# Trunk steps and expert choices laid out anew beside row reads in a two-group diffusion backbone step

## The chip, the cores and the metric

The kernel runs on one core of one Trainium2 chip. The metric is device time in microseconds (us), the median of several runs. TensorE (PE) multiplies matrices, VectorE (DVE) and ScalarE (ACT) compute on elements, GpSimd (POOL) issues the indirect reads (gathers) here, and SyncE (SP) issues all other DMAs. All engines run on their own and meet at semaphores; each works through its instructions in the order of the program.

## The reference

Two groups of tokens, 128 context tokens and 512 latent tokens, pass through two layers with shared weights of 1024 columns. A layer mixes tokens by a gated linear recurrence (8 heads, forward and backward) and by latent attention (8 heads), then each token reads 128 experts out of 16384.

```python
def trunk_layer(x, cond, l, P, lb, ctx):
    shift1, scale1, gate1, shift2, scale2, gate2 = jnp.split(silu(cond) @ w_ada[l] + b_ada[l], 6)
    h = rmsnorm(x, norm_mix[l]) * (1 + scale1) + shift1
    hq, hff, hfb, hi, hgt, cq, ckv_raw, kpe = split(h @ w_in[l])
    o_f, S_f = chunk_gla(q, logf_f, v_in, S0_f)              # recurrence forward
    o_b, S_b = chunk_gla(q[:, ::-1], logf_b[:, ::-1], v_in[:, ::-1], S0_b)
    o = rmsnorm(o_f + o_b[:, ::-1]) * silu(hgt)
    attn = attend(q_nope, q_pe, k_nope, k_pe, v_att)         # keys and values from ckv @ wkvb
    x = x + gate1 * (concatenate([o, attn]) @ w_out[l])
    h2 = rmsnorm(x, norm_ffn[l]) * (1 + scale2) + shift2
    return x + gate2 * peer(h2, peer_wq[l], peer_keys[l], peer_u[l], peer_v[l])

def peer(xb, w_q, sub_keys, u, v):     # per block of 128 tokens, 8 heads
    v1, i1 = top_k(q1 @ k1, 16); v2, i2 = top_k(q2 @ k2, 16)
    best_s, idx = top_k(v1 + v2 over the 256 pairs, 16)
    act = gelu(xb . u[idx])
    return sum((softmax(best_s) * act) * v[idx])
```

The latent group of a layer reads a cached context and a recurrent state; the context group of each layer returns its own.

## The kernel before

**Passes, tiles and units.** A pass is a group in a layer: passes 0 to 3 are context and latents of layer 0, context and latents of layer 1, with 1, 4, 1 and 4 tiles of 128 tokens. Each tile is one unit of expert work, ten in all: unit 0 is pass 0, units 1 to 4 are pass 1, unit 5 is pass 2, units 6 to 9 are pass 3. A unit reads 128 u rows and 128 v rows for each of its 128 tokens; one gather brings 128 rows of 4 KB, one to a partition, into one of the ten places (GR = 10) of a ring. In this text one gather is called a row, because it is one row per partition. VectorE takes a dot product with each u row (step "u", two rows in a step). TensorE sums the v rows, weighted (step "v", two rows in a step, so 64 steps of either kind in a unit). Between the two stands "gelu", and "fin" adds the unit to x.

**Trunk steps** of a pass, with the tiles of weights that they stream from HBM in pieces of 512 KB through a ring of three places: "norm" (x normalised, transposed, scaled and shifted), "inp" (26 tiles of w_in, each for all token tiles of its batch), "small" (cached context and state), "fgate" (forget gates), "hg" (the scan: nine steps a token tile, each a product on TensorE and a doubling on VectorE), "hgS" (state sums over tiles), "hgfin" (output norm of the recurrence, before with the part that comes from the state), "latn" (norm of the latents, rotation), "latT", "kn", "va" (transposed latents, keys, values), then for a token tile "q", "sc", "pv" (queries, scores, values of the eight attention heads), "outp" (8 tiles of w_out), "norm", "wq" (16 tiles of w_q), "score" (products with the sub-keys). "topk" is the choice of the experts of one head, on VectorE; eight of them and "soft" are a unit's choice. "ada" are the 48 modulation tiles of a layer, 96 in all.

**The order.** `plan()` (L97) writes one list, PLAN, and every engine walks through it and emits its part of each step. `spread(a, b)` (L115) merges two lists so that both reach the end together, by costs written beside the steps. Each u stage and each v stage of a unit has trunk steps of a later tile spread beside it (`beside_u`, `beside_v`); `after` holds steps that stand alone between units: keys, attention and queries of unit 1 and its choice after unit 0, the choice of unit 6 after unit 5. Semaphore values come from `raises` and `tally`, so they follow the list.

**Gathers.** GpSimd issues them in the order of the list as soon as the head is chosen (u rows: semaphore "eh", one a head) or the transposed indices are there (v rows), and the place in the ring is free.

**Buffers that several steps share.** `hT` holds the normalised, transposed input of the projections; parts of the same memory are the scan's `Asb` (columns 3072 to 4096) and `Uc` (0 to 2048), the transposed latents, `mT`, and the weight rows of the latent norms, `qrow` and `kvrow`. `wkvb` holds the weights of keys and values, then the sub-keys (`keysT`); during scans it holds operands, as `wqb` does. `lat` holds the latents, then attention probabilities, then the sub-key scores. The last pass is projected in two batches, tiles 0 to 2 and tile 3, since tile 3 waits for the unit before.

## Time and profile before

| | |
|---|---|
| time, median of 3 runs | 5008.91 us (5006.93 to 5011.45) |
| profiled execution, its own time | 5006.78 us |
| span from first to last instruction | 5004.5 us |
| mean granted TensorE clock | 0.806 |
| busy: PE, DVE, ACT, POOL | 3174.2, 2901.0, 582.1, 2810.7 us |
| DMA | 1610.48 MB, mean 322 GB/s |
| of it the gathers | 1342.34 MB |

No engine is busy for more than two thirds of the span, and the DMA engines moved 418 GB/s in the best slices but 322 in the mean. So the table does not say what bounds the kernel; each stretch has to be looked at by itself. Of a windows row the reader should take the length of the stretch, the busy time of the engines and the DMA rate together.

### The profile page before, as it was taken

How to read it: one execution, taken by the hardware profiler on the slowest of the kernel's cores; microseconds unless marked ns; L12 is line 12 of the kernel's file. 1: busy time of each engine (PE TensorE's matmuls, PEld its weight loads, DVE VectorE, ACT ScalarE, POOL GpSimd, SP SyncE). 2: the span in 40 equal slices, each digit the busy share in tenths (PEclk: the TensorE clock that was granted, in tenths of full speed). 3: DMA queues.
4: the chain of work that ended last, by engine and by line, in shares of the span. 5: the costliest groups of instructions: out<-in, count | busy, mean ns of one | idle time of the engine just before them, and what ended most of it. 6: DMA issues, size and time to landing. Idle time of an engine off the chain costs nothing. (4 is left out here: it accounts for less than half of the span.)

```text
span 5004.5 us, 51288 instructions
## 1 busy us (share of the span) xinstructions
PE 3174.2 (63%) x18926; PEld 1961.4 (39%) x18926; DVE 2901.0 (58%) x7102; ACT 582.1 (12%) x1275; POOL 2810.7 (56%) x2565
## 2 busy tenths in 40 slices
PE   6746987735676576568467955784557657657136
PEld 5542834524424423525333753343431441441001
DVE  1348675178547647673873469514874774784750
ACT  2201012201001001101111011220100100100000
POOL 0006672017667667755875644331667767767776
PEclk9677997766896797789689976897579779679569
DMA  6447894239999999989998976674799999999999
GB/s 222 158 143 266 360 357 168 71 119 355 410 419 341 407 419 353 385 357 376 362 405 346 376 296 194 223 256 160 265 403 417 345 418 418 339 419 418 350 406 371
DMA packets 447494, 1610.48 MB, mean 322 GB/s; under 512 B 55312, under 2 KB 57744, under 8 KB 445584
## 3 DMA queue, kind: packets, MB, share of 16 engines
q0 software_dynamic: 368640, 1342.34, 69.6%
q1 hardware_dynamic: 78608, 264.88, 14.3%
q8 instruction: 152, 2.49, 0.2%
q14 instruction: 94, 0.77, 0.0%
HBM read 1603.58 MB, written 3.44 MB: 321 GB/s over the span
## 5 line engine op out<-in xcount | busy, mean ns | idle before, releaser
L571 POOL DMA_INDIRECT ring<-in_peer_u,eidx x1280 | 1577.8, 1233 | 1389.9 <-DVE eidx L1394 619.9
L1418 DVE CUSTOM_DVE_ANT_0 ring<-ring,h 128x1024 f32<-128x1024 f32 x1280 | 1532.3, 1224 | 341.0 <-DMA ring<-in_peer_u,eidx 332.8
L571 POOL DMA_INDIRECT ring<-in_peer_v,eidxT x1280 | 1232.6, 963 | 781.3 <-PE acc L861 456.2
L861 PE MATMUL acc<-ring,wz 128*32 128x512 f32 x5120 | 1175.5, 616 | 295.5 <-DMA ring<-in_peer_v,eidxT 285.0
L861 PEld LDWEIGHTS acc<-ring,wz 128*32 128x32 f32 x5120 | 274.3, 111 | 1037.4 <-issue 963.2
L814 PE MATMUL pp<-hT,wring 128*128 128x128 f32 x2560 | 358.1, 303 | 110.6 <-DMA wring<-in_w_q 104.1
L814 PEld LDWEIGHTS pp<-hT,wring 128*128 128x128 f32 x2560 | 337.0, 215 | 138.7 <-DMA wring<-in_w_q 114.5
L613 PE MATMUL tb<-ident,lat 128*128 128x128 f32 (+1 forms) x412 | 103.3, 400 | 354.4 <-DVE lat L1400 269.8
L784 PE MATMUL tb<-U,lat 128*128 128x64 f32 x672 | 150.0, 398 | 232.9 <-ACT lat L901 232.9
L654 PE MATMUL pp<-wring,hT 128*128 128x128 f32 (+1 forms) x2240 | 266.6, 281 | 20.8 <-DMA wring<-in_w_in 15.8
L654 PEld LDWEIGHTS pp<-wring,hT 128*128 128x128 f32 x2240 | 260.7, 197 | 35.2 <-DMA wring<-in_w_in 23.7
L648 PE MATMUL pp<-hT,wring 128*128 128x128 f32 (+2 forms) x960 | 228.7, 399 | 20.0 <-DMA wring<-in_w_in 13.4
L784 PEld LDWEIGHTS tb<-U,lat 128*128 128x128 f32 x672 | 135.5, 300 | 262.4 <-ACT lat L901 262.4
L1433 DVE TENSOR_TENSOR acc<-acc,gate 128x512 f32<-128x512 f32 x10 | 7.0, 700 | 382.9 <-ACT gate L901 382.9
L613 PEld LDWEIGHTS tb<-ident,lat 128*128 128x128 f32 (+1 forms) x412 | 78.2, 212 | 375.2 <-DVE lat L1400 272.1
L808 PE MATMUL pp<-wring,hT 128*128 128x128 f32 x1280 | 179.8, 307 | 59.0 <-DMA wring<-in_w_out 51.7
L808 PEld LDWEIGHTS pp<-wring,hT 128*128 128x128 f32 x1280 | 172.3, 220 | 69.1 <-DMA wring<-in_w_out 56.8
L613 PE MATMUL tb<-ident,gl 128*128 128x128 f32 x10 | 4.7, 475 | 296.8 <-DVE gl L1425 296.8
L648 PEld LDWEIGHTS pp<-hT,wring 128*128 128x128 f32 x960 | 147.5, 205 | 110.4 <-issue 60.7
L1455 DVE TENSOR_TENSOR mods<-pp,bada 128x2 f32<-128x2 f32 x96 | 15.3, 160 | 260.2 <-PE pp L831 254.0
L769 PE MATMUL pp<-U,GT 96*128 96x128 f32 (+1 forms) x288 | 156.2, 694 | 6.3 <-ACT GT L901 6.3
L613 PE MATMUL tb<-ident,xn 128*128 128x128 f32 x160 | 37.6, 412 | 193.1 <-DVE xn L1147 193.1
...
## 6 DMA issues: line engine op xcount, KB each, us to landing
...
wring<-in_w_in SPq DMA_DIRECT2D x125, 512.0 KB, 6.6
...
ring<-in_peer_u,eidx POOLq DMA_INDIRECT x1280, 7.2
ring<-in_peer_v,eidxT POOLq DMA_INDIRECT x1280, 7.2
...
```

Of the source, the lines that this page charges most:

```text
L571: pool.indirect_dma_start(ring[:, n % GR, :], None, A[table], bass.IndirectOffsetOnAxis(ap=rows, axis=0),).then_inc(s_g[n % GR], 16)
L613: ins = nc.tensor.transpose(tb[0:m, n % 2, i * P:(i + 1) * P], piece, ident[:, :])
L648: ins = nc.tensor.matmul(out[:, 0:n], wt[:, c, :], hT[:, c, t0 * P:t1 * P], start=(c == 0), stop=(c == KC - 1))
L654: ins = nc.tensor.matmul(out[:, (t - t0) * P:(t - t0) * P + m], hT[:, c, t * P:(t + 1) * P], wt[:, c, 0:m], start=(c == 0), stop=(c == KC ...
L769: ins = nc.tensor.matmul(b[:, k0:k0 + kn], QT[0:DQ, hh, :], kT[0:DQ, hh, k0:k0 + kn], start=True, stop=True)
L784: ins = nc.tensor.matmul(tb[:, bank, 256:256 + DK], PT[:, hi, a, :], vatt[:, a, hh * DK:(hh + 1) * DK], start=(a == 0), stop=(a == kt_n - 1))
L808: project_chunk(i, "id", lambda out, w, m, c: nc.tensor.matmul(out, m, w, start=(c == 0), stop=(c == KC - 1)))
L814: project_chunk(i, "ia", lambda out, w, m, c: nc.tensor.matmul(out, w, m, start=(c == 0), stop=(c == KC - 1)))
L861: ins = nc.tensor.matmul(acc[32 * q:32 * q + 32, half * 512:(half + 1) * 512], wz[:, at:at + 32], row[:, half * 512:(half + 1) * 512], sta ...
L1418: v.tensor_tensor_reduce(rows, rows, h2[:, u % 2, :], 1.0, 0.0, ALU.mult, ALU.add, dot[:, n:n + 1])\
L1433: v.tensor_tensor(acc[:, 0:512], acc[:, 0:512], gate[:, :], ALU.mult).then_inc(C["rb"], 1)
L1455: v.tensor_tensor(mods[:, l, col, :], pp[:, (n + i) % 2, 0:2], bada[:, l, col:col + 1].to_broadcast([P, 2]), ALU.add).then_inc(C["id"], 1)
```

## The change

It writes the plan anew and adapts what hangs on the order.

- **Choice and read.** For units 0, 1 and 6, `chosen_and_read` sets two heads of the choice first and then puts the u steps of each head between the following heads. The dots of the last two heads come after.
- **Moved steps.** 24 of the modulation tiles of layer 0 move from beside the scan to beside keys and attention. Three norms more and w_in tiles of unit 1's pass stand beside choice and u0, the last six w_in tiles, forget gate and latents in v0. Attention and "queries" (outp, norm, wq, score) of a tile may stand in different stages: queries of units 2 and 7 stand in v1 and v6, two attentions in u2, pass 2's norm, projections and scan in v2, its keys and attention in u3, its queries and choice in v3. Pass 3's projections stand in u4, its scans in v4, the fourth tile's in u5, its keys, first attention and queries in v5.
- **Latents earlier.** "latn" stands after the forget gate and ahead of the scans. Its weight rows are loaded at a step of their own ("rows"), as wkvb and wqb are ("wb") and the sub-keys ("keys", five loads for four).
- **State part and output norm apart.** "hgo" adds the part from the state, "hgfin" stands after "va".
- **Four fifths.** The steps beside the v steps are placed at 0.8 of their place, so that they all come within the first four fifths of a unit's v rows.
- **Buffers and waits.** The fourth tile's input has its own place `hT1`, `qrow` and `kvrow` move to columns 2048 on; ScalarE waits for "hg" ahead of its copy of the queries, for "hg" and "cn" ahead of the gate row, and VectorE's norm of the fourth tile of pass 3 waits for the scan of the third.

```diff
--- before.py
+++ after.py
@@ -71,13 +71,19 @@
     return out
 
 
+def norms(p, b):
+
+    return [(("norm", p, t, 0), 8) for t in range(*BATCHES[p][b])]
+
+
 def projections(p, b, lo=0, hi=N_IN):
 
     t0, t1 = BATCHES[p][b]
-    out = [(("norm", p, t, 0), 8) for t in range(t0, t1)] if lo == 0 else []
-    out += [(("inp", p, b, j), 2 * max(1, (t1 - t0) * 0.9)) for j in range(lo, hi)]
+    out = [(("inp", p, b, j), 2 * max(1, (t1 - t0) * 0.9)) for j in range(lo, hi)]
     if hi == N_IN:
-        out += ([(("small", p), 0)] if b == 0 else []) + [(("fgate", p, b), 4)]
+        out.append((("fgate", p, b), 4))
+        out += [(("small", p), 0)] if b == 0 else []
+        out += [(("rows", p), 0), (("latn", p), 3 + 3 * NT[p])] if b == len(BATCHES[p]) - 1 else []
     return out
@@ -88,20 +94,27 @@
 
 def keys_values(p):
 
-    nt, big = NT[p], 3.5 if PASSES[p][0] else 1
-    out = [(("hgS", p), 5)] if PASSES[p][0] else []
-    out += [(("hgfin", p, t), 4) for t in range(nt)]
-    return out + [(("latn", p), 3 + 3 * nt), (("latT", p), 3 * nt), (("kn", p), 10 * big), (("va", p), 4 * big)]
-
-
-def tile(p, t):
+    nt, g = NT[p], PASSES[p][0]
+    out = [(("wb", p), 0)]
+    if g:
+        out += [(("hgS", p), 5)] + [(("hgo", p, t), 2) for t in range(nt)]
+    out += [(("latT", p), 3 * nt), (("kn", p), 20 if g else 6), (("va", p), 9 if g else 2)]
+    return out + [(("hgfin", p, t), 4) for t in range(nt)]
+
+
+def attention(p, t):
 
     out = [(("q", p, t), 8), (("sc", p, t, 0), 2)]
     for hh in range(H):
         if hh + 1 < H:
             out.append((("sc", p, t, hh + 1), 3))
         out.append((("pv", p, t, hh), 4))
-    out += [(("outp", p, t, i), 5) for i in range(N_OUT // WCH)] + [(("norm", p, t, 1), 10)]
+    return out
+
+
+def queries(p, t):
+
+    out = [(("outp", p, t, i), 5) for i in range(N_OUT // WCH)] + [(("norm", p, t, 1), 10)]
     return out + [(("wq", p, t, i), 5) for i in range(N_WQ // WCH)] + [(("score", p, t), 6)]
@@ -111,7 +124,7 @@
     return [(("topk", u, hh), 7.5) for hh in range(H)] + [(("soft", u), 2)]
 
 
-def spread(a, b):
+def spread(a, b, until=1.0):
 
     def placed(steps):
         total, at, out = sum(us for _, us in steps), 0.0, []
@@ -120,37 +133,61 @@
             at += us
         return out
 
-    both = sorted([(x, 0, i, step) for i, (x, step) in enumerate(placed(a))]
-                  + [(x, 1, i, step) for i, (x, step) in enumerate(placed(b))])
-    return [step for _, _, _, step in both]
+    merged = sorted([(x, 0, i, step) for i, (x, step) in enumerate(placed(a))]
+                  + [(x * until, 1, i, step) for i, (x, step) in enumerate(placed(b))])
+    return [step for _, _, _, step in merged]
+
+
+def spread_pairs(a, b):
+
+    return [(step, 3) for step in spread(a, b)]
+
+
+def chosen_and_read(p, t, beside):
+
+    u = U0[p] + t
+    heads = choice(p, t)
+    share = TOPK // CU
+    out = [heads[0], heads[1]]
+    for hh in range(2, H):
+        out += [(("u", u, c), 2.6) for c in range((hh - 2) * share, (hh - 1) * share)] + [heads[hh]]
+    return spread(out + [heads[H]], beside), [(("u", u, c), 1) for c in range((H - 2) * share, NCU)]
 
 
 def plan():
 
-    first, last = modulations(0, 0, 2 * SECT), modulations(0, 2 * SECT, N_ADA)
-    out = [step for step, _ in first + projections(0, 0)]
-    out += spread(scans(0, 0, 1), last)
-    out += [step for step, _ in keys_values(0) + tile(0, 0) + choice(0, 0)]
-    beside_u = {0: projections(1, 0), 4: keys_values(2) + tile(2, 0),
-                5: projections(3, 0, 13) + projections(3, 1) + scans(3, 0, 2)}
-    beside_v = {0: scans(1, 0, 4), 4: choice(2, 0) + projections(3, 0, 0, 13),
-                5: scans(3, 2, 4) + keys_values(3) + tile(3, 0)}
-    after = {0: keys_values(1) + tile(1, 0) + choice(1, 0), 5: choice(3, 0)}
-    for p in (1, 3):
-        for t in range(1, NT[p]):
-            beside_u[U0[p] + t - 1] = tile(p, t)
-            beside_v[U0[p] + t - 1] = choice(p, t)
-    beside_v[1] = spread(beside_v[1], modulations(1, 0, N_ADA // 2))
-    beside_v[2] = spread(beside_v[2], modulations(1, N_ADA // 2, N_ADA))
-    beside_v[1], beside_v[2] = [[(step, 4) for step in beside_v[u]] for u in (1, 2)]
-    beside_v[3] += projections(2, 0) + scans(2, 0, 1)
-    beside_v[NU - 1] = [(("y", u), 3) for u in range(NU - 5, NU - 1)]
+    def alone(steps):
+        return [step for step, _ in steps]
+
+    out = alone(modulations(0, 0, 2 * SECT) + norms(0, 0) + projections(0, 0))
+    out += spread(scans(0, 0, 1), modulations(0, 2 * SECT, 3 * SECT))
+    out += spread(keys_values(0) + attention(0, 0), modulations(0, 3 * SECT, N_ADA))
+    out += alone([(("keys", 0), 0)] + queries(0, 0))
+    entry = {0: (0, 0, norms(1, 0) + projections(1, 0, 0, 16)), 1: (1, 0, []), 6: (3, 0, [])}
+    ahead = {1: keys_values(1) + attention(1, 0) + [(("keys", 1), 0)] + queries(1, 0)}
+    beside_u = {0: projections(1, 0, 16, 20), 1: attention(1, 1),
+                2: attention(1, 2) + attention(1, 3) + queries(1, 2),
+                3: keys_values(2) + attention(2, 0) + [(("keys", 1), 0)] + queries(1, 3),
+                4: norms(3, 0) + projections(3, 0),
+                5: norms(3, 1) + projections(3, 1) + scans(3, 3, 4) + keys_values(3)[:6],
+                6: attention(3, 1), 7: attention(3, 2) + queries(3, 2), 8: attention(3, 3) + queries(3, 3)}
+    beside_v = {0: projections(1, 0, 20) + scans(1, 0, 4),
+                1: queries(1, 1) + spread_pairs(choice(1, 1), modulations(1, 0, N_ADA // 2)),
+                2: modulations(1, N_ADA // 2, N_ADA) + choice(1, 2) + norms(2, 0) + projections(2, 0) + scans(2, 0, 1),
+                3: choice(1, 3) + [(("keys", 2), 0)] + queries(2, 0) + choice(2, 0),
+                4: scans(3, 0, 3), 5: keys_values(3)[6:] + attention(3, 0) + [(("keys", 3), 0)] + queries(3, 0),
+                6: queries(3, 1) + choice(3, 1), 7: choice(3, 2), 8: choice(3, 3),
+                9: [(("y", u), 3) for u in range(NU - 5, NU - 1)]}
     for u in range(NU):
-        out += spread([(("u", u, c), 1) for c in range(NCU)], beside_u.get(u, []))
+        out += alone(ahead.get(u, []))
+        rest = [(("u", u, c), 1) for c in range(NCU)]
+        if u in entry:
+            steps, rest = chosen_and_read(*entry[u])
+            out += steps
+        out += spread(rest, beside_u.get(u, []))
         out.append(("gelu", u))
-        out += spread([(("v", u, c), 1) for c in range(NCV)], beside_v.get(u, []))
+        out += spread([(("v", u, c), 1) for c in range(NCV)], beside_v[u], 0.8)
         out.append(("fin", u))
-        out += [step for step, _ in after.get(u, [])]
     return out + [("y", NU - 1)]
...
@@ -511,33 +558,34 @@
                 if name == "small":
                     p, = a
                     g, l = PASSES[p]
-                    if p:
+                    if g:
                         sp.wait_ge(C["it"], after(("score", p - 1, NT[p - 1] - 1), "it"))
                         sp.wait_ge(C["tk"], U0[p])
                         sp.wait_ge(C["tp"], after(("soft", U0[p] - 1), "tp"))
-                    if g:
                         sp.dma_start(ckv[:, 0, :], A["cache_ckv"][l]).then_inc(s_sw, 16)
                         sp.dma_start(kpe[:, 0, :], A["cache_kpe"][l]).then_inc(s_sw, 16)
                         sp.dma_start(S[:, :, :, :], A["state"][l]).then_inc(s_sw, 16)
-                elif name == "latn":
+                elif name == "rows":
+                    p, = a
+                    sp.wait_ge(C["it"], after(("inp", p, len(BATCHES[p]) - 1, N_IN - 1), "it"))
+                    sp.dma_start(qrow[:, :], A["qrow"][PASSES[p][1]]).then_inc(s_row, 16)
+                    sp.dma_start(kvrow[:, :], A["kvrow"][PASSES[p][1]]).then_inc(s_row, 16)
+                elif name == "wb":
                     p, = a
                     g, l = PASSES[p]
                     sp.wait_ge(C["it"], after(("hg", p, NT[p] - 1, LV - 1), "it"))
-                    sp.dma_start(qrow[:, :], A["qrow"][l]).then_inc(s_row, 16)
-                    sp.dma_start(kvrow[:, :], A["kvrow"][l]).then_inc(s_row, 16)
                     sp.dma_start(wkvb[:, :, :], A["wkvb"][l]).then_inc(s_wb, 16)
                     sp.dma_start(wqb[:, :, :], A["wqb"][l]).then_inc(s_wb, 16)
-                    if g:
-                        continue
-                    sp.wait_ge(C["ia"], after(("hg", p, 0, LV - 1), "ia"))
-                    sp.dma_start(O["state"][l], Uc[:, :, 0, :].rearrange("p d (g n) -> p d g n", n=DK)).then_inc(s_Sst, 16)
-                    sp.wait_ge(C["cn"], before(k, "cn") + 1)
-                    sp.dma_start(O["ckv"][l], ckv[:, 0, :]).then_inc(s_out, 16)
-                    sp.dma_start(O["kpe"][l], kpe[:, 0, :]).then_inc(s_out, 16)
-                elif name == "va":
-                    p = a[0]
-                    sp.wait_ge(C["it"], before(k + 1, "it"))
-                    sp.dma_start(keysT, A["keys"][PASSES[p][1]]).then_inc(s_keys, 16)
+                    if not g:
+                        sp.wait_ge(C["ia"], after(("hg", p, 0, LV - 1), "ia"))
+                        sp.dma_start(O["state"][l], Uc[:, :, 0, :].rearrange("p d (g n) -> p d g n", n=DK))\
+                            .then_inc(s_Sst, 16)
+                        sp.wait_ge(C["cn"], after(("latn", p), "cn"))
+                        sp.dma_start(O["ckv"][l], ckv[:, 0, :]).then_inc(s_out, 16)
+                        sp.dma_start(O["kpe"][l], kpe[:, 0, :]).then_inc(s_out, 16)
+                elif name == "keys":
+                    sp.wait_ge(C["it"], before(k, "it"))
+                    sp.dma_start(keysT, A["keys"][PASSES[a[0]][1]]).then_inc(s_keys, 16)
                 elif name == "y":
                     i = a[0] - (NU - 5)
                     if i == 0:
...
@@ -1019,6 +1069,7 @@
 
             def queries(k, p, t):
                 b = got_pair(before(k, "it"))
+                act.wait_ge(C["hg"], before(k, "hg"))
                 copy(qn.rearrange("p (a n) -> p a n", a=2), b.rearrange("p (a n) -> p a n", a=2)[:, :, 0:QL])\
                     .then_inc(C["ia"], 1)
                 for i in range(2):
@@ -1050,6 +1101,8 @@
                 for i in range(2):
                     copy(mT[:, 4 * i:4 * i + 4, :], got_t(before(k, "tp") + i)).then_inc(C["te"], 1)
                 act.wait_ge(C["td"], before(k, "td"))
+                act.wait_ge(C["hg"], before(k, "hg"))
+                act.wait_ge(C["cn"], before(k, "cn"))
                 copy(xn[:, :], got_pair(before(k, "it"))).then_inc(C["ia"], 1)
 
             def peer_queries(k, p, t, step):
@@ -1143,6 +1196,8 @@
                 g = PASSES[p][0]
                 if before(k, "tp"):
                     dve.wait_ge(C["tp"], before(k, "tp"))
+                if not which and t == BATCHES[p][-1][0] > 0:
+                    dve.wait_ge(C["it"], after(("hg", p, t - 1, LV - 1), "it"))
                 rms(k, x[:, g + t, :], xn[:, :], st, D)
                 v.tensor_scalar(xn[:, :], x[:, g + t, :], st[:, 3:4], None, ALU.mult).then_inc(C["xn"], 1)
...
@@ -1246,6 +1301,15 @@
                 ins.then_inc(C["S"], 1)
                 dve.wait_ge(C["S"], before(k, "S") + 1)
 
+            def from_state(k, p, t):
+
+                n = before(k, "it")
+                dve.wait_ge(C["it"], n + 1)
+                src = pp[:, n % 2, :].rearrange("p (e m) -> p e m", e=2)[:, :, 0:256]
+                dst = o[:, t, :].rearrange("p (g e n) -> p e g n", e=2, n=DK)
+                v.tensor_tensor(dst, src.rearrange("p e (g n) -> p e g n", n=DK), dst, ALU.add).then_inc(C["id"], 1)
+                dve.wait_ge(C["id"], before(k, "id") + 1)
+
             def out_norm(k, p, t):
 
                 l = PASSES[p][1]
@@ -1253,13 +1317,6 @@
                     dve.wait_ge(C["tp"], before(k, "tp"))
                 if t == 0:
                     dve.wait_ge(C["ia"], after(("hg", p, NT[p] - 1, LV - 1), "ia"))
-                if PASSES[p][0]:
-                    n = before(k, "it")
-                    dve.wait_ge(C["it"], n + 1)
-                    src = pp[:, n % 2, :].rearrange("p (e m) -> p e m", e=2)[:, :, 0:256]
-                    dst = o[:, t, :].rearrange("p (g e n) -> p e g n", e=2, n=DK)
-                    v.tensor_tensor(dst, src.rearrange("p e (g n) -> p e g n", n=DK), dst, ALU.add).then_inc(C["id"], 1)
-                    dve.wait_ge(C["id"], before(k, "id") + 1)
                 ov = o[:, t, :].rearrange("p (h n) -> p h n", n=DK)
                 sq = xn[:, 0:512].rearrange("p (h n) -> p h n", n=DK)
                 link(v.tensor_tensor(sq, ov, ov, ALU.mult))
...
```

## Rows read from the trace of the kernel before

**Rows 1.** The page, part 5: TensorE on the v rows.

```profile
L861 PE MATMUL acc<-ring,wz 128*32 128x512 f32 x5120 | 1175.5, 616 | 295.5 <-DMA ring<-in_peer_v,eidxT 285.0
```

**Rows 2.** Table of stages (windows); the first line names the columns.

```profile
core 0: us, PE busy (x) PEld busy (x) DVE busy (x) ACT busy (x) POOL busy (x), PEclk, DMA share, GB/s
399.00:631.00 232.00, 195.65 (x1121) 146.70 (x1121) 170.43 (x287) 33.34 (x68) 155.41 (x128) 0.88 0.87 338
631.00:804.00 173.00, 160.05 (x1312) 73.69 (x1312) 122.58 (x216) 34.70 (x69) 119.14 (x119) 0.99 0.94 365
804.00:1030.00 226.00, 159.48 (x887) 123.07 (x883) 52.95 (x143) 48.00 (x90) 0.00 (x0) 0.74 0.24 79
1030.00:1109.00 79.00, 1.35 (x3) 0.94 (x4) 72.57 (x302) 2.18 (x4) 9.61 (x10) 0.53 0.18 67
1109.00:1322.00 213.00, 118.83 (x627) 100.73 (x625) 168.55 (x308) 27.39 (x55) 154.41 (x127) 0.71 0.95 358
1322.00:1513.00 191.00, 140.96 (x948) 51.45 (x948) 77.34 (x331) 10.41 (x37) 120.15 (x128) 0.99 1.03 418
2141.00:2364.00 223.00, 181.04 (x1141) 89.77 (x1142) 109.23 (x371) 25.99 (x66) 123.80 (x129) 0.93 0.93 360
2364.00:2586.00 222.00, 96.67 (x574) 84.91 (x573) 171.99 (x316) 29.29 (x66) 164.06 (x129) 0.70 0.98 380
2586.00:2791.00 205.00, 169.66 (x778) 67.53 (x778) 80.21 (x317) 21.49 (x54) 121.96 (x127) 0.94 0.94 365
2791.00:2973.00 182.00, 137.10 (x1068) 132.82 (x1064) 111.32 (x191) 22.72 (x54) 104.47 (x84) 0.88 0.91 353
2973.00:3091.00 118.00, 46.28 (x370) 41.87 (x370) 113.27 (x201) 18.87 (x33) 59.78 (x44) 0.53 0.61 188
3091.00:3436.00 345.00, 279.91 (x1812) 156.11 (x1812) 111.06 (x248) 65.38 (x126) 118.44 (x121) 0.89 0.68 237
3520.00:3735.00 215.00, 119.78 (x628) 101.14 (x626) 168.80 (x309) 27.29 (x55) 158.85 (x126) 0.69 0.94 353
3735.00:3896.00 161.00, 123.37 (x514) 29.95 (x514) 73.99 (x305) 4.19 (x13) 119.18 (x126) 0.98 1.02 418
3896.00:5004.50 1108.50, 620.51 (x2863) 300.73 (x2861) 666.21 (x1518) 73.63 (x161) 814.35 (x762) 0.80 0.98 387
```

**Rows 3.** Timeline of VectorE, unit 1: start us, us, instruction.

```profile
1109.26 1.23 DVE L1418 CUSTOM_DVE_ANT_0 ring<-ring,h 128x1024 f32<-128x1024 f32 x1
...
1110.41 1.22 DVE L1418 CUSTOM_DVE_ANT_0 ring<-ring,h 128x1024 f32<-128x1024 f32 x1
```

**Rows 4.** Timeline of TensorE in v3: soft step, then two scan steps.

```profile
2219.24 0.47 PE L613 MATMUL tb<-ident,lat 128*128 128x128 f32 x1 [17.64 <-DVE lat L1400]
...
2345.61 1.16 PE L677 MATMUL pp<-wqb 64*128 64x128 f32 x16 [1.27 <-DVE wqb L1192]
...
2349.88 1.16 PE L677 MATMUL pp<-wqb 64*128 64x128 f32 x16 [0.59 <-DVE wqb L1192]
```

**Rows 5.** Windows of trunk steps, three alone, two in v5.

```profile
850.00:889.00 39.00, 34.41 (x114) 16.25 (x114) 0.00 (x0) 17.51 (x27) 0.00 (x0) 0.87 0.00 0
889.00:955.00 66.00, 49.82 (x185) 36.30 (x184) 12.74 (x44) 15.71 (x36) 0.00 (x0) 0.62 0.10 40
955.00:1030.00 75.00, 58.61 (x443) 54.64 (x442) 4.75 (x7) 11.26 (x19) 0.00 (x0) 0.90 0.55 168
3214.00:3338.00 124.00, 108.30 (x484) 48.67 (x484) 12.71 (x45) 34.47 (x66) 44.95 (x48) 0.90 0.63 224
3338.00:3435.00 97.00, 82.89 (x574) 59.09 (x574) 4.76 (x7) 11.30 (x20) 20.97 (x22) 0.95 0.72 253
```

**Rows 6.** Windows inside v3: choice, norm, projections.

```profile
2141.00:2220.00 79.00, 47.75 (x198) 11.93 (x202) 72.76 (x301) 3.05 (x9) 47.58 (x50) 0.87 0.90 365
2220.00:2230.00 10.00, 8.25 (x42) 2.92 (x35) 3.21 (x8) 4.61 (x12) 3.83 (x4) 0.56 0.45 145
2230.00:2318.00 88.00, 87.07 (x576) 55.26 (x574) 0.00 (x0) 9.74 (x29) 40.56 (x44) 1.00 1.00 390
```

43 lines of the change are left out of this document (26 added, 17 removed).

## The prediction

> **What bounds the kernel now.** I read the page first, then the table of stages, then single stages in order of time. The page gives TensorE's work on the 1280 v rows, 1175.5 us, 0.92 a row [rows 1]. The table of stages shows which stream a stage waits for [rows 2]. I call the stage in which the u rows of unit n are read un and the next one vn. With only a choice of experts beside it a v stage takes 161 us at 418 GB/s: the transfers set it, 1.26 us a row. A u stage with a whole tile beside it takes 213 to 215 us at a DMA share of 0.95: transfers again. But some stages are set by a chain of engines. The choice alone takes 79 us of VectorE with the row stream nearly still (67 GB/s). The trunk of unit 1 alone takes 226 us at 79 GB/s. v0 (four scans, 173 us) and v5 (345 us at 237 GB/s) wait for their trunk steps. u5 is 182 us of transfers (39 weight tiles and 84 rows) and then 118 us of VectorE (44 rows, two scans).
>
> **Rules taken from rows.** *Dots.* With the rows there, they start 1.15 us apart [rows 3], so 128 are 147 us of VectorE. *Choice.* 79 us, 9.6 a head; TensorE meets it only at the soft step, where it stood 17.6 us in v3 [rows 4]. Each v row behind that step stands too, since TensorE works in the order of the plan. *Scan step.* 4.27 us from start to start, and TensorE waits for VectorE in each [rows 4]; 38.4 a tile. *Other steps, alone and beside rows* [rows 5]: latT, kn and va 39 us alone, the queries and attention of a tile 66, both together 124 beside 26 pairs of v rows; output to scores 75 alone, 97 beside 16 pairs. *Weight tile.* In v3 a stretch of 88 us holds 26 projection tiles and 20 pairs of rows, TensorE busy for 87 [rows 6]. A pair is 1.84 [rows 1], which leaves 51 us, 1.95 a tile. So beside weights the rows **add**. 97 less 16 x 1.84 is 68: output to scores is 68 plus 1.84 a pair.
>
> **What the four fifths do.** A v stage is 64 pairs. Before, the steps lie over all 64, now over 51, and 13 pairs stand behind the last step. Where the chain of steps is longer than the rows' transfer, rows can't run ahead: the ring holds ten. Then the 13 pairs come after the chain: 26 rows x 1.26 = 33 us, less what a full ring saves, which I count as five or six rows (the others only cover the way of a transfer): **26 us**. Bounds 20 (ten rows saved) and 33 (none). Where transfers bound the stage anyway, the four fifths cost nothing.
>
> **Stage by stage**, new against before [rows 2].
> - *Start to unit 0's scores*: 8 modulation tiles stay beside the scan, 24 move beside keys and attention. What the one frees the other takes; the load of wkvb loses the steps that covered it. 317 for 320, bounds 300 and 330.
> - *Choice and u0*: the dots start after two heads, with the heads between: 79 + 147 + four norms with waits 16 + 2 = 244 for 311. Transfers (78 MB at about 370 GB/s, the u stages' rate) need 210 and are hidden.
> - *v0*: six projection tiles of four token tiles (26 of them were most of 196 us busy in u0, some 7.2 each at a clock of 0.88), 37 us, + 11 pairs 20; forget gate 7; latents with their row load, now ahead of the scans, 15 (11 if the load is covered); start of a tile 4; four scans 154; tail 26, end 1: 264 for 173. In u0 the projections lay under transfers; here nothing covers them.
> - *Trunk of unit 1 alone*: the latents are gone (-11). The output norms now stand behind kn and va on ScalarE, and the added wait for them ahead of its copy of the queries holds back everything of the attention: +9 (0 to 18). SP's wait ahead of the keys holds back the w_out tiles behind it, 0 to 5. 224 for 226.
> - *Choice and u1*: 79 + 96 dots 110 + the attention of unit 2 beside the last 32 dots, 66 (53 if only VectorE counts, 80 if dots delay its chain) + 2 = 257 for 292.
> - *v1*: the output to scores of unit 2 has moved here, 22 pairs: 68 + 40 = 108. Then 29 pairs with the choice and 24 modulation tiles: 100 (79 is the choice alone; 43 MB at 418 need 103, less the ring; 125 if tiles stall behind heads). Tail by transfers 30. 238 for 191.
> - *u2, v2, u3*: u2 has two attentions and one set of queries: 222 (213 to 240). v2 runs, one after another, 24 modulation tiles with 9 pairs (22 MB, 52 us), choice 79, norm 9, 26 tiles with 13 pairs 50 + 24 = 74, gate and latents 13, scan 37, tail 26, ends 2: 292. u3 holds what u4 held: 222. Together 736 for 628 (1513 to 2141).
> - *v3*: choice 79, output to scores of unit 5 (20 pairs) 68 + 37 = 105, a second choice 79, tail and ends 28: 291 for 223. The 16 pairs beside a choice fill only 40 of its 79 us.
> - *u4*: projections of three token tiles, some 140 us of TensorE, under 80 MB at 370: 218 for 222. *v4*: three scans 119 against 51 pairs 130, then 13 pairs: 167 for 205. The added wait of the fourth norm for the scan before it stands in u5 and finds it done.
> - *u5*: 26 tiles and 60 rows are 45 MB, 120 us; then 68 dots 78, latents with their load 17, scan 36, gate, state sums and their waits 19: 270 for 300. *v5*: latT to the end of the attention 105 + 20, output norms 18, output to scores with 20 pairs 105, tail and ends 26: 274 for 345.
> - *Choice and u6*: 5 for the end of unit 5 + 79 + 110 + 66 = 260 for 299 (84 + 215). *v6*: output to scores of unit 7 with 28 pairs 68 + 52 = 120, choice 79, tail and ends 28: 227 for 161.
> - *The rest*: 1108.5, unchanged: a choice alone fits into four fifths of a v stage.
>
> The fifth load of the keys is 1 MB, 2.5 us of transfers, hidden by v3's choice. The sum: 317 + 244 + 264 + 224 + 257 + 238 + 736 + 291 + 218 + 167 + 270 + 274 + 260 + 227 + 1108.5 = **5095.5** against 5004.5. Around the span lie 2.3 us, and the median of the runs is 2 us over the profiled one: 5100. So the starts of units 0, 1 and 6 gain 67, 35 and 39 us and u4 to v5 143, while v0 to v3 and v6 lose more, because long chains lie where TensorE must also serve rows in order.
>
> **Rivals.** *The rows cover the weights* (faster). If in v0 to v3, v5 and v6 a pair cost TensorE nothing beside weights, only transfers would count: 20 + 20 + 9 + 33 + 50 + 32 = 164 us less, 4935. For it: TensorE is at 123 of 161 us in a v stage with no trunk step, with room left. Against: the stretch of v3 in which it is full. It decides wherever tiles and pairs together stay under the transfers. *Cheap tails.* If the rows behind the last step ran at TensorE's pace from what has landed, five tails fell from 26 to 6: 5000. Against: those rows wait for the same transfers. *The slow clock.* In v3 the granted clock was 0.87 in the 79 us of the choice, 0.56 in the ten after it and 1.00 in the next 88 [rows 6]; the levels are 1.2 and 2.4 GHz. Longer waits stand in v2 and v3 now. If the slow level held through the tiles behind them, their 74 and 83 us of TensorE work would double: 5255. The Trainium skill ("TensorE: Matmul & The Clock Gate", HAM oscillation) tells of a kernel in which every wait for data was followed by a burst at half clock; by it each burst in v2 and v3 would pay. Row and rule differ in length: the row shows ten microseconds of payment and then the full clock. *That the change doesn't do what it says*: the heads between the dots might still wait for rows; but a head and 16 dots take 28 us and 16 rows 23, so I give it no share.
>
> **Chances and range.** The forecast 0.60 (the bounds of its terms, not all of one sign, give 5020 to 5180), slow clock 0.12, covered weights 0.14, cheap tails 0.14. A change under 0.2% (10 us) is about what can't be told from none. Faster: 0.14 and 0.05 of the cheap tails, 0.19. Same: 0.08 of them. Slower: the rest, 0.73. The range 4990 to 5200 leaves out the covered weights and the upper end of the clock case, about 0.2.
>
> **What would show it.** Dots of units 0, 1 and 6 starting some 20 us after the first head, and these starts 30 to 70 us shorter. v0 about 264, v2 and v3 about 290, with TensorE idle for 30 to 40 us at a soft step; v6 near 227; v rows alone, with no trunk step beside them, in the last 26 us of each. Wrong would be: v6 or v1 at 418 GB/s all through, v3 under 250, u5 near 300 still.

## The result: 5184 us, slower by 3.5%, with the waits where the chains lie

The changed kernel takes 5183.91 us (median; 5172.59 to 5197.57) against 5009.67 us for the kernel before; the ratio is 1.0349, with a 95% interval from 1.0323 to 1.0376. The forecast was 5100 us, with a range from 4990 to 5200. The sign and the range hold; the loss, 174 us, is nearly twice the 91 us of the sum. Two single executions among the experiments, 11425 us (four fifths undone) and 5562 us (the same cure for the kernel before), were slow at granted clocks of 0.23 and 0.54 and stand in no ratio.

The span of the profiled execution is 5177.9 us. First the table of stages of the changed kernel, in the same stages as [rows 2]. Column names stand in its first line.

```profile
core 0: us, PE busy (x) PEld busy (x) DVE busy (x) ACT busy (x) POOL busy (x), PEclk, DMA share, GB/s
0.00:328.00 328.00, 237.44 (x2046) 197.22 (x2046) 64.30 (x193) 65.36 (x167) 0.34 (x5) 0.81 0.56 183
328.00:585.00 257.00, 152.83 (x738) 102.83 (x738) 231.09 (x577) 30.75 (x66) 180.05 (x136) 0.78 0.85 310
585.00:851.00 266.00, 216.55 (x1698) 122.11 (x1699) 137.97 (x275) 38.89 (x76) 118.66 (x121) 0.93 0.75 261
851.00:1072.00 221.00, 163.66 (x883) 126.55 (x882) 42.22 (x94) 46.86 (x89) 0.00 (x0) 0.72 0.21 69
1072.00:1342.00 270.00, 53.55 (x174) 38.28 (x174) 233.25 (x603) 18.08 (x43) 183.94 (x138) 0.52 0.77 265
1342.00:1595.00 253.00, 188.85 (x1401) 100.69 (x1401) 81.81 (x335) 21.26 (x54) 117.80 (x125) 0.88 0.92 354
1595.00:1848.00 253.00, 170.90 (x834) 137.26 (x833) 180.48 (x356) 43.81 (x96) 166.98 (x132) 0.69 0.89 321
1848.00:2166.00 318.00, 212.25 (x1561) 109.69 (x1553) 114.96 (x404) 33.17 (x89) 119.70 (x125) 0.85 0.80 293
2166.00:2385.00 219.00, 99.27 (x579) 86.71 (x579) 172.05 (x325) 28.21 (x67) 161.56 (x132) 0.69 0.97 377
2385.00:2674.50 289.50, 173.94 (x971) 82.33 (x971) 147.78 (x595) 16.35 (x31) 118.07 (x124) 0.83 0.72 278
2674.50:2890.00 215.50, 152.72 (x905) 124.03 (x906) 169.90 (x285) 29.04 (x64) 164.18 (x132) 0.82 0.99 388
2890.00:3059.00 169.00, 150.98 (x1112) 62.72 (x1112) 92.00 (x162) 25.88 (x52) 123.26 (x125) 0.99 0.98 382
3059.00:3303.00 244.00, 107.28 (x773) 99.91 (x773) 207.21 (x389) 27.24 (x62) 169.07 (x132) 0.65 0.91 344
3303.00:3574.00 271.00, 226.87 (x1251) 116.61 (x1251) 32.41 (x79) 48.38 (x93) 113.18 (x119) 0.92 0.80 291
3574.00:3851.00 277.00, 57.98 (x195) 41.38 (x194) 236.07 (x607) 19.58 (x45) 180.87 (x138) 0.52 0.75 258
3851.00:4068.00 217.00, 165.73 (x971) 79.83 (x972) 77.92 (x309) 14.59 (x28) 118.05 (x125) 0.92 0.90 354
4068.00:5177.90 1109.90, 621.76 (x2861) 305.17 (x2860) 665.59 (x1518) 73.44 (x161) 810.83 (x762) 0.79 0.98 386
```

Read the last figure of each row, the DMA rate. Of the v stages v7, v8 and v9, which lie in the last row, run as before, and v4 (2890 to 3059) is faster, with 382 GB/s for 365. The long chains show in the others: v0 (585 to 851) has fallen from 365 to 261 GB/s, v3 (2385 to 2674.5) from 360 to 278. Now the lengths, against the terms of the sum (all in us; the first column is [rows 2] or what lies between its rows):

| stage | before | forecast | measured |
|---|---|---|---|
| start to the scores of unit 0 | 320 | 317 | 328 |
| choice and u0 | 311 | 244 | 257 |
| v0 | 173 | 264 | 266 |
| trunk of unit 1 alone | 226 | 224 | 221 |
| choice and u1 | 292 | 257 | 270 |
| v1 | 191 | 238 | 253 |
| u2, v2 and u3 | 628 | 222 + 292 + 222 | 253 + 318 + 219 |
| v3 | 223 | 291 | 289.5 |
| u4 | 222 | 218 | 215.5 |
| v4 | 205 | 167 | 169 |
| u5 | 300 | 270 | 244 |
| v5 | 345 | 274 | 271 |
| choice and u6 | 299 | 260 | 277 |
| v6 | 161 | 227 | 217 |
| the rest | 1108.5 | 1108.5 | 1109.9 |

Eight of the seventeen terms came out within 5 us. The sum was 82 us too low, and nearly all of it lies in the starts (11 + 13 + 13 + 17), v1 (15), u2 (31) and v2 (26), with u5 (26) and v6 (10) the other way.

v2, the stage with most steps beside it, shows how the time is spent. Windows of the changed kernel, in order: 24 modulation tiles, choice, norm, projections, gate and latents, scan, tail.

```profile
1848.00:1914.00 66.00, 49.06 (x496) 24.70 (x488) 4.01 (x25) 6.88 (x26) 16.67 (x18) 0.78 0.91 342
1914.00:1992.00 78.00, 26.38 (x123) 6.44 (x122) 72.28 (x300) 1.51 (x2) 28.99 (x31) 0.72 0.57 227
1992.00:2002.00 10.00, 7.41 (x38) 2.46 (x39) 3.28 (x9) 4.98 (x13) 4.64 (x5) 0.77 0.37 112
2002.00:2087.00 85.00, 74.28 (x518) 52.89 (x520) 0.30 (x2) 10.13 (x30) 23.64 (x26) 0.98 0.87 306
2087.00:2095.00 8.00, 3.02 (x30) 0.72 (x20) 4.82 (x17) 4.07 (x8) 5.24 (x5) 0.82 0.78 254
2095.00:2133.00 38.00, 30.68 (x268) 17.28 (x272) 30.27 (x54) 4.79 (x11) 19.00 (x20) 0.95 0.86 292
2133.00:2166.00 33.00, 21.43 (x104) 5.20 (x96) 0.00 (x0) 0.82 (x2) 21.51 (x23) 0.84 1.00 388
```

In the second row VectorE is busy for 72 of 78 us and TensorE for 26, and the rows come at 227 GB/s: TensorE had done the pairs that the plan puts beside the choice and stood at the soft step for 42.8 us (timeline of TensorE):

```profile
1991.84 0.48 PE L661 MATMUL tb<-ident,lat 128*128 128x128 f32 x1 [42.82 <-DVE lat L1457]
```

In v3 it stood 31.4 and 40.7 us at the two soft steps. In the fourth row it is the other way round, with VectorE at 0.30 us of 85. These two rows are 163 us of two engines taking turns.

The last row, the tail, is where the four fifths show. TensorE at the end of v2, timeline (start us, us, instruction, idle before it), and below it GpSimd at the same time:

```profile
2131.53 1.15 PE L747 MATMUL pp<-V,xn 128*64 128x64 f32 x32 [0.74 <-ACT xn L948]
2132.62 5.34 PE L908 MATMUL acc<-ring,wz 128*32 128x512 f32 x40
2146.33 5.43 PE L908 MATMUL acc<-ring,wz 128*32 128x512 f32 x16 [8.37 <-DMA ring<-in_peer_v,eidxT]
2152.04 1.91 PE L908 MATMUL acc<-ring,wz 128*32 128x512 f32 x8 [0.28 <-DMA ring<-in_peer_v,eidxT]
2154.53 1.91 PE L908 MATMUL acc<-ring,wz 128*32 128x512 f32 x8 [0.58 <-DMA ring<-in_peer_v,eidxT]
```

```profile
2129.49 0.94 POOL L619 DMA_INDIRECT ring<-in_peer_v,eidxT  x1 [0.30 <-issue]
2134.79 0.94 POOL L619 DMA_INDIRECT ring<-in_peer_v,eidxT  x1 [4.36 <-PE acc L908]
2136.04 0.94 POOL L619 DMA_INDIRECT ring<-in_peer_v,eidxT  x1 [0.30 <-issue]
```

The last product of the scan (L747) starts at 2131.5. Then TensorE sums five pairs of rows at once (x40 is 40 matmuls, eight a pair) from the full ring in 5.3 us, stands 8.4 us, and from there goes one pair every 2.5 us to 2166.4. GpSimd had stood for 4.4 us, since no place was free, and issued again at 2134.8; that row is used at 2146.3, 11.5 us later, together with the second of its pair, which landed 10.2 us after its own issue. So the ten rows in the ring save nothing here: they are used up while the first new ones are on their way. From the end of the last product to the last v matmul the tail is 33.7 us, the full 26 rows.

### The profile page after: what moved, and what is told of

Read it like the earlier page. It is cut to its first block and busy times, and to the rows that moved or that the text cites. A ratio compares the mean times of both kernels' runs of the same rounds, so it can differ in the third digit from the quotient of the medians.

```text
span 5177.9 us, 51311 instructions
## 1 busy us (share of the span) xinstructions
PE 3152.6 (61%) x18926; PEld 1933.3 (37%) x18926; DVE 2887.0 (56%) x7102; ACT 580.9 (11%) x1275; POOL 2846.5 (55%) x2565
## 5 line engine op out<-in xcount | busy, mean ns | idle before, releaser
L619 POOL DMA_INDIRECT ring<-in_peer_u,eidx x1280 | 1604.2, 1253 | 1198.1 <-DVE eidx L1451 599.9
L908 PE MATMUL acc<-ring,wz 128*32 128x512 f32 x5120 | 1159.8, 635 | 246.8 <-DMA ring<-in_peer_v,eidxT 237.4
L908 PEld LDWEIGHTS acc<-ring,wz 128*32 128x32 f32 x5120 | 264.0, 114 | 954.7 <-issue 891.5
L697 PE MATMUL pp<-hT,wring 128*128 128x128 f32 (+2 forms) x960 | 228.9, 402 | 24.6 <-DMA wring<-in_w_in 15.3
L1415 DVE MAX8 v<-lat 128x8 f32<-128x128 f32 x160 | 46.9, 293 | 312.8 <-ACT lat L948 238.9
```

The source lines that it names most:

```text
L619: pool.indirect_dma_start(ring[:, n % GR, :], None, A[table], bass.IndirectOffsetOnAxis(ap=rows, axis=0),).then_inc(s_g[n % GR], 16)
L697: ins = nc.tensor.matmul(out[:, 0:n], wt[:, c, :], h[:, c, 0:n], start=(c == 0), stop=(c == KC - 1))
L908: ins = nc.tensor.matmul(acc[32 * q:32 * q + 32, half * 512:(half + 1) * 512], wz[:, at:at + 32], row[:, half * 512:(half + 1) * 512], sta ...
L1415: link(v.max(vals[:, 0:8], src))
```

## Experiments

Each experiment is an edit of one of the two kernels; where it is several edits at once, the text says so. Each ratio is against the kernel before as it ran beside that experiment: 5012.19 us (median) for the four fifths undone, three fifths, two chains and unit 6, 5011.67 us for the last experiment, 5019.59 us for the others. Lengths of stages, where no row is shown, are from the end of the last v matmul or dot to the next such end in that kernel's timeline.

### The four fifths undone

```diff
-        out += spread([(("v", u, c), 1) for c in range(NCV)], beside_v[u], 0.8)
+        out += spread([(("v", u, c), 1) for c in range(NCV)], beside_v[u], 1.0)
```

> The changed kernel with the four fifths alone undone: the steps beside the v rows lie over all 64 pairs again, the order of the trunk steps stays. Theory of the tails: 13 pairs of rows stand behind the last step in v0, v2, v3, v5 and v6, 33 us each by the 2.5 us a pair at which they stream, and some 20 us in v1. Laying them among the steps again takes back 185 us, less 31 pairs more beside weights at 1.84 us, 57 us. So about 5050 us, with v2 and v3 ending within 5 us of their last step. Rival, that the four fifths cost nothing and the moved chains are all: 5184 within 10. Rival that they are all and the moved chains nothing: 5010.

Measured: 5036.58 us, ratio 1.0041 (1.0024 to 1.0059). So 147 us by the medians (154 by the ratios) of the 174 come from the four fifths on top of this order, and the moved steps by themselves leave 20 to 27. The end of v2 in this kernel, TensorE's timeline:

```profile
2079.71 1.16 PE L726 MATMUL pp<-wqb 64*128 64x128 f32 x16 [1.27 <-DVE wqb L1247]
2080.80 1.91 PE L908 MATMUL acc<-ring,wz 128*32 128x512 f32 x8
...
2086.26 1.15 PE L747 MATMUL pp<-V,xn 128*64 128x64 f32 x32 [0.74 <-ACT xn L948]
2087.34 1.91 PE L908 MATMUL acc<-ring,wz 128*32 128x512 f32 x8
2089.18 2.05 PE L674 MATMUL pp<-ident,mods 128*128 128x128 f32 x16
```

Pairs (L908) stand between scan steps to the end; after the last product of the scan (L747, 2086.3) comes one pair, and at 2089.2 the stage is over. v0 is 23 us shorter than in the changed kernel, v1 27, v2 34, v5 26, v6 20. v3 is 62 shorter, but the first dot of unit 4 comes 31 us later than it would: TensorE is done, and VectorE is still choosing the experts of unit 5, which stands ahead of those dots. The gain is what the tail cost less the pairs that went back beside the weights.

### Three fifths

```diff
-        out += spread([(("v", u, c), 1) for c in range(NCV)], beside_v[u], 0.8)
+        out += spread([(("v", u, c), 1) for c in range(NCV)], beside_v[u], 0.6)
```

> The changed kernel with three fifths in the place of four: 26 pairs behind the last step. Theory of the tails: 33 us more in each of v0, v1, v2, v3, v5 and v6 and some 20 in v4, less 57 us of pairs that no longer stand beside weights: about 5340 us, the tail of v2 66 us for 34. Rival, that the place of the steps is of no account: 5184.

Measured: 5364.58 us, ratio 1.0705 (1.0682 to 1.0729). Each 13 pairs more behind the steps cost about the same again: 147 us for the first, 181 for the second. v0 grew by 34 us, v1 by 20, v2 by 28, v3 by 27, v4 by 15, v5 by 22 and v6 by 29, while v7 and v8, with a choice alone, stayed at 161. The tail of v2 is 68 us for 34.

### The four fifths alone, in the order before

```diff
-def spread(a, b):
+def spread(a, b, until=1.0):
...
-                  + [(x, 1, i, step) for i, (x, step) in enumerate(placed(b))])
+                  + [(x * until, 1, i, step) for i, (x, step) in enumerate(placed(b))])
...
-        out += spread([(("v", u, c), 1) for c in range(NCV)], beside_v.get(u, []))
+        out += spread([(("v", u, c), 1) for c in range(NCV)], beside_v.get(u, []), 0.8)
```

> The kernel before with the four fifths alone added, every other place as it was. Theory: the tail costs where a chain is longer than the rows, so in v0 (173 to about 193), v3 (223 to 247), v4 (206 to 226) and v5 (345 to 355), and nothing in the others: 5080 us. Rival, that the price is one of the v rows themselves and falls on all stages with steps beside (eight of them, some 25 us each): 5200. Rival, that it costs only with the moved steps: 5010.

Measured: 5110.96 us, ratio 1.0173 (1.0156 to 1.0190), 91 us more than the kernel before beside it, where 70 were expected. Windows of this kernel: v0, v1, v3, v4, v5.

```profile
631.00:831.00 200.00, 155.61 (x1314) 73.16 (x1314) 122.17 (x219) 35.19 (x70) 123.38 (x120) 0.94 0.88 328
1351.00:1543.50 192.50, 140.38 (x946) 49.67 (x946) 77.96 (x331) 10.41 (x37) 120.22 (x129) 0.98 1.03 419
2168.00:2423.00 255.00, 185.64 (x1138) 91.19 (x1138) 109.11 (x373) 26.11 (x66) 122.49 (x127) 0.88 0.84 320
2642.00:2867.50 225.50, 172.06 (x779) 68.08 (x780) 80.73 (x318) 21.64 (x55) 120.35 (x127) 0.91 0.87 328
3165.00:3534.00 369.00, 282.93 (x1814) 159.78 (x1815) 111.23 (x248) 65.17 (x126) 117.70 (x121) 0.88 0.64 222
```

Measured from the last dot in both kernels, v0 is 200 for 175, v3 255 for 223, v4 225 for 206, v5 369 for 345. v1, with 24 modulation tiles and a choice beside, is 192.5 for 191 at 419 GB/s: there the transfers of rows and weights set the time and the order is free. The mechanism and its places are as expected: 25, 32, 19 and 24 us, where 20, 24, 20 and 10 were expected. Why v0, v3 and v5 pay more was not tried. Both rivals fall, the one that all stages pay and the one that only moved steps do.

### Two chains side by side

```diff
-                2: modulations(1, N_ADA // 2, N_ADA) + choice(1, 2) + norms(2, 0) + projections(2, 0) + scans(2, 0, 1),
-                3: choice(1, 3) + [(("keys", 2), 0)] + queries(2, 0) + choice(2, 0),
+                2: modulations(1, N_ADA // 2, N_ADA) + norms(2, 0) + spread_pairs(choice(1, 2), projections(2, 0, 0, 20))
+                + projections(2, 0, 20) + scans(2, 0, 1),
+                3: [(("keys", 2), 0)] + spread_pairs(choice(1, 3), queries(2, 0)[:-1]) + queries(2, 0)[-1:] + choice(2, 0),
```

> The changed kernel with two chains laid side by side: in v2 the choice lies beside the first 20 projection tiles, in v3 the first choice beside output and queries of unit 5 (the scores behind both). Four fifths as they are. Theory of the chain: a choice of 79 us on VectorE stands ahead of 75 to 107 us of TensorE in both stages, and TensorE with the rows waits for it; side by side some 60 us fall away in each: v2 about 258 for 318, v3 about 230 for 290, 5065 us in all. Rival, that these stages are bound by rows and weights (v2 93 MB, v3 81 MB) at the rate they had: v2 and v3 within 15 us of before this edit, about 5170.

Measured: 5063.22 us, ratio 1.0101 (1.0082 to 1.0120). v2 is 269 us for 325 and v3 233 for 294, from last dot to last v matmul: 116 of the 121 us. Windows of v2 in this kernel: modulation tiles, then norm to scan, then the tail.

```profile
1837.00:1910.00 73.00, 52.42 (x532) 28.08 (x533) 4.34 (x27) 11.79 (x32) 18.78 (x20) 0.82 0.93 357
1910.00:2072.00 162.00, 141.52 (x977) 79.76 (x975) 111.15 (x380) 25.53 (x62) 81.24 (x84) 0.96 0.93 352
2072.00:2106.00 34.00, 22.91 (x118) 5.99 (x113) 0.00 (x0) 1.08 (x2) 21.70 (x24) 0.85 1.00 392
```

The middle row holds in 162 us the trunk steps that took 219 us in the changed kernel (rows two to six of v2 there), with TensorE busy for 142 of them and VectorE for 111. This is the clearest evidence for the chain: nothing was taken out, only the two engines' work was laid over each other. The transfers, which the rival named, rose from 293 to 359 GB/s over the stage.

### Unit 6 as before

```diff
-    entry = {0: (0, 0, norms(1, 0) + projections(1, 0, 0, 16)), 1: (1, 0, []), 6: (3, 0, [])}
-    ahead = {1: keys_values(1) + attention(1, 0) + [(("keys", 1), 0)] + queries(1, 0)}
+    entry = {0: (0, 0, norms(1, 0) + projections(1, 0, 0, 16)), 1: (1, 0, [])}
+    ahead = {1: keys_values(1) + attention(1, 0) + [(("keys", 1), 0)] + queries(1, 0), 6: choice(3, 0)}
...
-                6: attention(3, 1), 7: attention(3, 2) + queries(3, 2), 8: attention(3, 3) + queries(3, 3)}
+                6: attention(3, 1) + queries(3, 1), 7: attention(3, 2) + queries(3, 2), 8: attention(3, 3) + queries(3, 3)}
...
-                6: queries(3, 1) + choice(3, 1), 7: choice(3, 2), 8: choice(3, 3),
+                6: choice(3, 1), 7: choice(3, 2), 8: choice(3, 3),
```

> The changed kernel with unit 6 as in the kernel before: its choice alone ahead, a whole tile beside u6, a choice alone in v6. Theory: what reading between the heads saves at the start of unit 6 (277 us for 299) is less than what the queries of unit 7 cost in v6 (217 for 161), so 494 us become 460 and the time 5150. Rival, that the slow part is elsewhere and reading between the heads is a gain here too: 5205.

Measured: 5146.08 us, ratio 1.0271 (1.0244 to 1.0297), 38 us under the changed kernel. From the end of v5 to the end of v6 it takes 455 us for 493. Reading between the heads saves 18 us at the start of unit 6. But the sub-key scores and the attention share the buffer `lat`, so by the plan attention begins after the last head and the queries slip into v6, which costs 57.

### The best of both

Three edits together: all 64 pairs, the two chains side by side, unit 6 as before.

> The changed kernel with three edits together: the steps over all 64 pairs, the two chains of v2 and v3 side by side, unit 6 as before. Theory: the gains come from different stretches and add nearly, 147 + 121 + 37 less about 20, since v2 and v3 then near their transfers (93 MB and 81 MB, 222 and 193 us): about 4900 us. Rival, that a stage freed of its chain hands the wait to the next one: above 4960.

Measured: 4929.65 us, ratio 0.9823 (0.9799 to 0.9847): faster than both kernels, by 1.8% against the kernel before. Windows of v2, of v3, and of the start of unit 6 with u6:

```profile
1792.50:2041.00 248.50, 216.71 (x1602) 113.77 (x1602) 115.79 (x407) 37.48 (x96) 122.89 (x128) 0.92 0.98 385
2255.00:2470.00 215.00, 169.81 (x970) 81.96 (x970) 147.17 (x595) 16.25 (x33) 120.22 (x126) 0.94 0.96 385
3350.70:3643.70 293.00, 122.81 (x647) 103.38 (x645) 244.43 (x613) 30.21 (x60) 163.29 (x137) 0.65 0.73 276
```

v2 and v3 run at 385 GB/s now and are near their transfers. As ratios the three edits taken singly come to 0.0308 + 0.0248 + 0.0078, together they are 0.0526: some 54 us count twice, where 20 were expected. In v2 the two edits took 34 and 56 us singly and 76 together, 14 less. In v3 with the late start of u4 they took 31 and 60, and 74 together, 17 less. In v6 the first edit's 20 us went with the queries that the third took away. That is 51 of the 54.

With the starts of units 0 and 1 as before too (an excerpt, against the changed kernel):

```diff
...
-    entry = {0: (0, 0, norms(1, 0) + projections(1, 0, 0, 16)), 1: (1, 0, []), 6: (3, 0, [])}
+    entry = {}
...
-    beside_u = {0: projections(1, 0, 16, 20), 1: attention(1, 1),
+    beside_u = {0: norms(1, 0) + projections(1, 0), 1: attention(1, 1) + queries(1, 1),
...
-    beside_v = {0: projections(1, 0, 20) + scans(1, 0, 4),
-                1: queries(1, 1) + spread_pairs(choice(1, 1), modulations(1, 0, N_ADA // 2)),
+    beside_v = {0: scans(1, 0, 4),
+                1: spread_pairs(choice(1, 1), modulations(1, 0, N_ADA // 2)),
...
```

The choices of units 0 and 1 stand alone behind their scores, and the 32 modulation tiles beside the scan.

> The same three edits and the starts of units 0 and 1 as before too (no dots between heads, all projections of pass 1 beside u0, the queries of unit 2 beside u1, the modulation tiles beside the scan). Theory: from the start of the choice of unit 0 to the end of v1 the order before took 1193 us, the changed order with all 64 pairs 1219; so 20 us less than the kernel of the three edits, about 4880. Rival, that reading between the heads gains its 30 to 60 us a start: 60 us more than it, 4960.

Measured: 4928.95 us, ratio 0.9825 (0.9806 to 0.9844), no different from the last. Neither 20 us less nor 60 more: at units 0 and 1 the two orders come to the same time. The run moves projections, queries and modulation tiles together with the dots, so it does not show what reading between the heads is worth by itself.

### The same cure for the kernel before

```diff
-    beside_v[3] += projections(2, 0) + scans(2, 0, 1)
+    n2, n3 = projections(2, 0), projections(3, 0, 0, 13)
+    beside_v[3] = n2[:1] + [(step, 3) for step in spread(beside_v[3], n2[1:21])] + n2[21:] + scans(2, 0, 1)
+    beside_v[4] = n3[:3] + [(step, 5) for step in spread(choice(2, 0), n3[3:])]
```

> The kernel before with the choice laid beside the projections in v3 (20 tiles of pass 2) and in v4 (13 tiles of pass 3), the norm ahead of both. Theory of the chain: v3 223 to about 175, v4 206 to about 190, since TensorE then has 117 us of rows and 66 of tiles; 4950 us. Rival, that rows and tiles bound these stages: 5005.

Measured: 4968.94 us, ratio 0.9896 (0.9876 to 0.9915), 51 us under the kernel before where 59 were expected. v4 is 183 us for 206; v3 is 202 for 223, less than the 48 us expected. v3 in this kernel:

```profile
2143.00:2345.10 202.10, 178.96 (x1139) 88.89 (x1140) 109.94 (x371) 25.89 (x66) 122.86 (x128) 0.97 1.00 399
```

The DMA share is 1.00, at 399 GB/s for 360, and TensorE is busy for 179 of the 202 us. So once the chain is out of the way the rival's bound, rows and tiles, comes next; the expectation had named it and gone below it.

### What bounds u2

```diff
-                2: attention(1, 2) + attention(1, 3) + queries(1, 2),
+                2: attention(1, 2) + attention(1, 3),
...
-                2: modulations(1, N_ADA // 2, N_ADA) + choice(1, 2) + norms(2, 0) + projections(2, 0) + scans(2, 0, 1),
+                2: queries(1, 2) + modulations(1, N_ADA // 2, N_ADA) + choice(1, 2) + norms(2, 0) + projections(2, 0) + scans(2, 0, 1),
```

> The changed kernel with output to scores of unit 3 moved from u2 to the head of v2, so that u2 has its two attentions alone. Theory: u2 (246 us from the end of v1 to its last dot, predicted 222 from the transfers of 80 MB) is a chain, two attentions of 72 us and 100 us of output and queries in a row with dots between. Without the queries its chain is 144 us and the transfers of 67 MB set it, 183 us as in u9; v2 grows by 68 us of chain, so about 5190 in all. Rival, that VectorE with 128 dots and its trunk work is u2's bound: it is busy 180 us and would still be 178, so u2 stays above 215.

Measured, a single execution: 5238.1 us, beside 5011.67 us for the kernel before. Its stages up to v1 agree with the changed kernel's within 2 us. Windows of u2 and v2:

```profile
1595.00:1805.00 210.00, 107.58 (x364) 77.15 (x360) 177.44 (x348) 31.77 (x74) 168.69 (x127) 0.58 0.91 319
1805.00:2224.00 419.00, 285.19 (x2026) 173.55 (x2026) 119.98 (x412) 45.60 (x111) 124.70 (x131) 0.82 0.72 257
```

u2 fell from 246 us to its last dot to 209: neither 183 nor above 215. Its VectorE is busy for 177 of 210 us, waits 19.9 us for rows and 7.1 us for the attention's products, and the first dot starts 6 us into the window. So VectorE with its waits takes 209 us, and the chain of the queries added the other 37. Which of these waits could be had shorter was not tried. v2 took 419 us, 95 more by the same measure, where 68 were expected.

## Why the prediction was right, and where it was too low

**The places and the mechanism.** "Where the chain of steps is longer than the rows' transfer, rows can't run ahead": shown by the pair of 0.8 and 1.0 in the same order (147 us), by the growth with three fifths, and by v7 and v8 and, in the order before, v1, which pay nothing where transfers bound them. "So beside weights the rows **add**": v0, v3 and v5 came within 3 us of sums made by it, and in the 85 us of projections in v2 TensorE is busy for 74.3 us, which is 24 for the 13 pairs and 50 for the 26 tiles. That a choice and TensorE's steps in v2 and v3 stand one after another, as the sum had them, is shown by laying them side by side. Of the signs named as wrong none came: v1 and v6 ran at 354 GB/s, v3 took 289.5 us, u5 244. TensorE stood 31 to 43 us at the soft steps of v2 and v3, where 30 to 40 was said.

**The tail's credit.** The step that took 33 us down to 26, "less what a full ring saves, which I count as five or six rows", failed. From the end of the last trunk step to the last v matmul the five tails of the changed kernel are 32.7 (v0), 33.7 (v2), 31.0 (v3), 32.7 (v5) and 31.0 us (v6). So the credit is nothing in v2 and at most 2 us elsewhere. That is 5 to 8 us in each of five stages, 31 in all, and hidden in v0, v3, v5 and v6 by errors the other way.

**Weights beside few pairs.** The projections of v2 were 1.95 us a tile, which held for a stretch with 20 pairs. With 13 the stretch is 85 us, so 85 - 24 = 61, 2.35 a tile, and TensorE is busy for 74 of the 85: the other 10.7 it waits for weights. The modulation tiles were costed at 52 us by transfers and took 66 at 342 GB/s, with 15.3 us of waits for weights. So the additive rule gives TensorE's work, and where few pairs stand beside the tiles the waits for weights come on top: together 25 us. Why the weights come late there was not tried. The tail's 8 and some 7 of small terms the other way make up the rest of v2's 26.

**v1.** Its three parts, in the changed kernel:

```profile
1342.00:1445.00 103.00, 88.05 (x638) 61.02 (x640) 4.75 (x7) 12.26 (x23) 40.10 (x43) 0.94 0.88 334
1445.00:1563.00 118.00, 77.66 (x660) 34.23 (x656) 77.06 (x328) 8.72 (x30) 55.20 (x58) 0.81 0.95 368
1563.00:1595.00 32.00, 23.15 (x109) 5.44 (x105) 0.00 (x0) 0.28 (x1) 22.50 (x24) 0.94 0.96 369
```

Output to scores 103 for 108; choice with modulation tiles 118 for 100; tail 32 for 30. The term with the wide bounds (79 to 125) was the one off, by 18. In these 118 us TensorE waits 39.8 us, in eight waits, for VectorE's step on the modulation tiles (L1512), which stands behind the heads; the v rows stand behind TensorE.

**u2.** 222 was the transfers' figure, and the stage took 253. Without the queries it was 37 us shorter, so their chain sets the length here. The bounds were 213 to 240, too narrow. A single tile had hidden under the transfers (TensorE 119 of 213 us busy in u1 [rows 2]), and I counted the second attention as hidden too.

**u5** came out 26 shorter. The sum had added a stretch of transfers and a stretch of VectorE. The rate over the whole stage was 344 GB/s with 207 of 244 us of VectorE busy, so the two overlapped more than in the stage it was modelled on. Which of its steps overlapped was not tried.

**The starts.** The dots began 20 us after the first head, as said (1072 and 1091). The starts cost 257, 270 and 277 for 244, 257 and 260. At units 1 and 6 most of the excess is the last part, attention beside 32 dots: from VectorE's soft step to the last dot it took 75 and 77 us, where 66 stood in the sum, with bounds from 53 to 80. What is over at unit 0, and the 11 us up to its scores, stay unexplained.

**The rivals.** Covered weights: fell, since TensorE's work on pairs and tiles adds, as above. Cheap tails: fell, since they are dearer. The slow clock, by windows of the changed kernel in v2: TensorE standing at the soft step, then two times five microseconds.

```profile
1949.00:1992.00 43.00, 0.18 (x2) 0.16 (x1) 39.91 (x165) 0.00 (x0) 3.96 (x4) 0.54 0.21 86
1992.00:1997.00 5.00, 3.90 (x17) 0.66 (x17) 2.55 (x9) 2.08 (x5) 0.85 (x1) 0.54 0.01 5
1997.00:2002.00 5.00, 3.50 (x21) 1.80 (x22) 0.73 (x1) 2.90 (x8) 3.78 (x5) 1.00 0.73 219
```

TensorE was idle for 43 us at a granted clock of 0.54, which is the level of 1.2 GHz for nearly all of it, stayed there for five microseconds more, and then had the full 2.4 GHz; over the 85 us of projections the granted clock is 0.98. After the 41 us at the second soft step of v3 it was 0.50 for five microseconds and 0.94 in the next five. So the slow level did not hold through the tiles behind the wait, and the rival's 155 us did not occur. The Trainium skill ("TensorE: Matmul & The Clock Gate", HAM oscillation) tells of a kernel with a burst at half clock behind every wait for data; the trace agrees for the first five microseconds of each burst, and these bursts are many times longer.

**The chances.** Slower was given 0.73. The time lies in the upper part of the range, between the forecast and the price of the slow clock, for neither of their reasons. The forecast's own bounds, 5020 to 5180, were missed by 4 us; the time lies in the stated range because room above them had been left for the slow clock, which did not come, and that part is luck. Several terms were low together: the starts, the tails, tiles with few pairs beside them, two attentions in one stage. In the tails and the tiles it is a wait for transfers that a fuller stage hides; that one cause stands behind all of them is not shown.
